# Splitting the low half of each weight block between GpSimd and VectorE, with GpSimd's transfers begun by SyncE

## What was changed

GpSimd computes columns 384 to 1023 of each `w_lo` and VectorE columns 0 to 383. TensorE and the loads into `raw` now wait for both (`lo_ready` and `lo_ready2`). All transfers that GpSimd began are begun by SyncE, in one order with the weight loads: the small inputs and the first eight modulation blocks come ahead of the first weight blocks, and later modulation blocks alternate with weight blocks.

```diff
+LOW = 384
...
                 n = base + RING * i + j
                 ge(sp, lo_ready, n - RING + 1)
+                ge(sp, lo_ready2, n - RING + 1)
                 sp.dma_start(raw[:, j, :], src(l, RING * i + j)).then_inc(raw_in[j], 16)
+
+            def mod_load(l, n, ring, here, s, used):
+
+                ge(sp, mod_used, used)
+                sp.dma_start(ring[:, s, :], ada[l, n]).then_inc(here[s], 16)
+
+            sp.dma_start(con[:], consts).then_inc(small_in, 16)
+            sp.dma_start(vec[:], vectors).then_inc(small_in, 16)
+            sp.dma_start(cond[:], c.partition_broadcast(P)).then_inc(c_in, 16)
+            sp.dma_start(rs[:, 0, :].bitcast(I32), positions.partition_broadcast(P)).then_inc(pos_in, 16)
+            sp.dma_start(xT[:], x).then_inc(x_in, 16)
+            for n in range(MOD_SLOTS):
+                mod_load(0, n, mod_ring0, mod_in0, n, 0)
+            for j in range(RING):
+                load(lambda l, m: win[l, m], 0, j, 0, 0)
+            for n in range(MOD_SLOTS, MOD_FIRST):
+                mod_load(0, n, mod_ring0, mod_in0, n % MOD_SLOTS, n - MOD_SLOTS + 1)
...
+                    if q == 0 and l == 0:
+                        with sp.Fori(1, (N_MOD - MOD_FIRST) // RING) as i:
+                            for j in range(RING):
+                                mod_load(0, MOD_FIRST + RING * i + j - 2, mod_ring1, mod_in1, j % 2,
+                                         MOD_FIRST + RING * i + j - 2 - 1)
+                                load(src, i, j, base, l)
...
+                        def both(i):
+                            for j in range(RING):
+                                load(src, i, j, base, l)
+                                if j % 2:
+                                    mod_load(1, 2 * i + j // 2, mod_ring1, mod_in1, j // 2, N_MOD + 2 * i + j // 2 - 1)
...
         @block.gpsimd
         def _(pool):
-            pool.dma_start(con[:], consts).then_inc(small_in, 16)
...
+            def low(n, j):
+
+                pool.wait_ge(hi_ready, n + 1)
+                nc.gpsimd.tensor_tensor(w_lo[:, j % 2, LOW:D], raw[:, j, LOW:D], w_hi[:, j % 2, LOW:D].bitcast(F32),
+                                        ALU.subtract).then_inc(lo_ready2, 1)
+
+            with pool.Fori(0, DEPTH * N_BLOCKS // RING) as i:
+                for j in range(RING):
+                    low(RING * i + j, j)
...
             def low(n, j):
 
                 dve.wait_ge(hi_ready, n + 1)
-                tt(w_lo[:, j % 2, :], raw[:, j, :], w_hi[:, j % 2, :].bitcast(F32), ALU.subtract).then_inc(lo_ready, 1)
+                tt(w_lo[:, j % 2, 0:LOW], raw[:, j, 0:LOW], w_hi[:, j % 2, 0:LOW].bitcast(F32),
+                   ALU.subtract).then_inc(lo_ready, 1)
...
                 pe.wait_ge(lo_ready, n + 1)
+                pe.wait_ge(lo_ready2, n + 1)
```

More of the change, by code:

```diff
@@ L217, in build @@
         raw_in = [sem(f"raw_in{s}") for s in range(RING)]
-        hi_ready, lo_ready, block_done, out_taken = map(sem, ("hi_ready", "lo_ready", "block_done", "out_taken"))
+        hi_ready, lo_ready, lo_ready2, block_done, out_taken = map(sem, (
+            "hi_ready", "lo_ready", "lo_ready2", "block_done", "out_taken"))
         small_in, x_in, c_in, pos_in = map(sem, ("small_in", "x_in", "c_in", "pos_in"))
@@ L262, in load @@
                 ge(sp, lo_ready, n - RING + 1)
+                ge(sp, lo_ready2, n - RING + 1)
                 sp.dma_start(raw[:, j, :], src(l, RING * i + j)).then_inc(raw_in[j], 16)
+            def mod_load(l, n, ring, here, s, used):
[12 more added lines that the diff above has]
+                mod_load(0, n, mod_ring0, mod_in0, n % MOD_SLOTS, n - MOD_SLOTS + 1)
+            for s in range(2):
+                mod_load(0, MOD_FIRST + s, mod_ring1, mod_in1, s, 0)
+            sp.wait_ge(trig_made, 1)
+            sp.dma_start(trig_dram, words(W_TRIG, 4 * SEQ)).then_inc(trig_out, 16)
             srcs = [(N_WIN, lambda l, m: win[l, m]), (N_WOUT, lambda l, m: wout[l, m]),
@@ L268, in _ @@
                 base = l * N_BLOCKS
-                for count, src in srcs:
+                for q, (count, src) in enumerate(srcs):
                     first = 0
-                    if base == 0:
+                    if q == 0:
+                        if l:
+                            for j in range(RING):
+                                load(src, 0, j, base, l)
+                            sp.wait_ge(y_done, l)
+                            sp.wait_ge(trig_out, 16)
+                            sp.dma_start(words(W_TRIG, 4 * SEQ), trig_dram).then_inc(trig_in, 16)
+                        sp.dma_start(words(W_DECAY, RH * DW), decay).then_inc(tables_in, 16)
+                        sp.dma_start(mask_t, mask).then_inc(tables_in, 16)
+                        first = 1
+                    if q == 0 and l == 0:
[4 more added lines that the diff above has]
+                                load(src, i, j, base, l)
+                        for j in range(2):
+                            mod_load(0, N_MOD - 2 + j, mod_ring1, mod_in1, j, N_MOD - 2 + j - 1)
+                        first = (N_MOD - MOD_FIRST) // RING
+                    if q == 4 and l + 1 < DEPTH:
+                        def both(i):
[3 more added lines that the diff above has]
+                                    mod_load(1, 2 * i + j // 2, mod_ring1, mod_in1, j // 2, N_MOD + 2 * i + j // 2 - 1)
                         for j in range(RING):
                             load(src, 0, j, base, l)
-                        first = 1
+                        sp.wait_ge(gate_used, (l + 1) * N_GATE)
+                        for s in range(2):
+                            mod_load(1, s, mod_ring1, mod_in1, s, 0)
+                        with sp.Fori(1, N_MOD // 2) as i:
+                            both(i)
+                        first = N_MOD // 2
                     with sp.Fori(first, count // RING) as i:
@@ L277, in _ @@
                             load(src, i, j, base, l)
+                    if q == 1:
+                        sp.wait_ge(att_out, TB * (l + 1))
+                        sp.dma_start(words(W_KT, 2 * PH * NKEYS), keys[l]).then_inc(keys_in, 16)
                     base += count
```

## What the kernel has to compute

```python
D_MODEL, SEQ, DEPTH, PEER_HEADS, PEER_NKEYS, PEER_TOPK = 1024, 256, 2, 8, 128, 16   # all float32
for l in range(DEPTH):
    mod = silu(c) @ ada_w[l] + ada_b[l]                     # 1024 x 6144
    sh1, sc1, g1, sh2, sc2, g2 = jnp.split(mod, 6, axis=-1)
    h = rmsnorm(x, norm1_g[l]) * (1.0 + sc1[:, None]) + sh1[:, None]
    # token_mixer: h @ w_in (1024 x 6656), retention, sliding-window attention, gates, merged @ w_out
    x = x + g1[:, None] * token_mixer(h, positions, w_in[l], ret_gn_g[l], sinks[l], w_out[l])
    h = rmsnorm(x, norm2_g[l]) * (1.0 + sc2[:, None]) + sh2[:, None]
    # peer: q = h @ wq, top 16 of 128 x 128 product keys for each of 8 heads, softmax gates,
    # sum over the chosen experts of gelu(h . u[e]) * gate * v[e]   (u, v: 16384 x 1024)
    x = x + g2[:, None] * peer(h, peer_wq[l], peer_k1[l], peer_k2[l], peer_u[l], peer_v[l])
return rmsnorm(x, final_g)
```

## The kernel as it stood

| what | value |
|---|---|
| median of 3 runs | 2453.64 us (2452.59 to 2454.14) |
| the profiled execution | 2454.29 us, span 2452.1 us |
| TensorE busy | 2226.6 us (91%) |
| VectorE busy | 1722.3 us (70%) |
| ScalarE busy | 1335.4 us (54%) |
| GpSimd busy | 57.8 us (2%), the issue of DMAs |
| mean granted TensorE clock | 0.973 |
| SyncE's DMA queue | 349.22 MB, 43.3% of 16 engines' span |
| GpSimd's DMA queue | 59.02 MB, 7.1% |
| chain that ended last | TensorE 81%, VectorE 12%, issue 2%, ScalarE 2%, DMA 1% |

### Its profile

One profiled execution on the slowest core, in us unless ns is written; L12 is line 12 of the kernel. 1 busy time (PEld: TensorE's weight loads), 2 busy tenths in 40 slices (PEclk: granted clock), 3 DMA queues, 4 the chain that ended last, 5 costly groups with the idle time before them and its releaser, 6 DMA issues.

```text
span 2452.1 us, 44513 instructions
## 1 busy us (share of the span) xinstructions
PE 2226.6 (91%) x14848; PEld 2023.5 (83%) x14848; DVE 1722.3 (70%) x3060; ACT 1335.4 (54%) x2216; POOL 57.8 (2%) x113
## 2 busy tenths in 40 slices
PE   1999979999997689999969996999999967999997
PEld 1988879999997578888868896999999955888885
DVE  6877547888746988877654665488885499566665
ACT  2336536666666755454533473566666666545453
POOL 2110000000000000100000000000000000000000
PEclk8999989999999999999979998999999999999998
DMA  7864534555452058887533343455554500555552
GB/s 277 265 215 137 164 120 154 174 180 178 163 172 93 0 172 287 291 288 254 191 124 122 116 147 106 155 176 181 178 179 162 179 1 17 190 195 190 195 191 91
DMA packets 111066, 409.04 MB, mean 167 GB/s; under 512 B 12384, under 2 KB 12400, under 8 KB 110240
## 3 DMA queue, kind: packets, MB, share of 16 engines
q1 hardware_dynamic: 95760, 349.22, 43.3%
q0 software_dynamic: 15248, 59.02, 7.1%
HBM read 406.62 MB, written 1.57 MB: 166 GB/s over the span
## 4 chain that ended last, share of the span: by engine, by line
PE 81%; DVE 12%; issue 2%; ACT 2%; DMA 1%; DVEq 0%; ACTq 0%; POOL 0%; POOLq 0%
PE ps L1173 28%; PE ps L922 16%; PE ps L926 15%; PE ps L923 15%; DVE h_hi L854 3%; DVE hot L854 2%; DVE big L862 1%; PE ps L1099 1%; PE ps L1030 1%; PE ps L940 1%; DMA hot<-in_ada 1%; DVE big L527 1%; PE ps L1154 1%; PE ps L1130 1%; DVE w_lo L522 1%
## 5 line engine op out<-in xcount | busy, mean ns | idle before, releaser
L522 DVE TENSOR_TENSOR w_lo<-raw,w_hi 128x1024 fp32r<-128x1024 f32 x664 | 811.0, 1222 | 377.4 <-ACT w_hi L335 353.1
L335 ACT CAST w_hi<-raw 128x1024 fp32r<-128x1024 f32 x664 | 695.3, 1047 | 552.5 <-PE ps L926 516.6
L922 PE MATMUL ps<-h_hi,w_hi 128*128 128x256 f32 x3136 | 791.8, 290 | 66.7 <-DVE h_lo L591 64.9
L923 PE MATMUL ps<-h_lo,w_hi 128*128 128x256 f32 x3136 | 775.3, 285 | 0.0
L922 PEld LDWEIGHTS ps<-h_hi,w_hi 128*128 128x128 f32 x3136 | 605.8, 193 | 92.5 <-issue 40.5
L923 PEld LDWEIGHTS ps<-h_lo,w_hi 128*128 128x128 f32 x3136 | 606.6, 193 | 0.9 <-issue 0.5
L926 PE MATMUL ps<-h_hi,w_lo 128*128 128x256 f32 x3136 | 442.1, 284 | 3.1 <-DVE w_lo L522 3.1
L926 PEld LDWEIGHTS ps<-h_hi,w_lo 128*128 128x128 f32 x3136 | 406.6, 193 | 3.9 <-DVE w_lo L522 3.9
L491 ACT CAST p_hi<-big 128x256 fp32r (+1 forms) x256 | 103.8, 406 | 351.1 <-PE ps L1173 346.1
L1173 PE MATMUL ps<-w_hi,p_hi 128*128 128x512 f32 x1024 | 273.9, 389 | 3.7 <-ACT p_hi L491 3.7
L1173 PE MATMUL ps<-w_hi,p_lo 128*128 128x512 f32 x1024 | 273.7, 389 | 0.0
(11 more groups left out here) (165 smaller groups left out, 1542.9 us busy)
## 6 DMA issues: line engine op xcount, KB each, us to landing
raw<-in_u SPq DMA_DIRECT2D x256, 512.0 KB, 3.4
raw<-in_v SPq DMA_DIRECT2D x256, 512.0 KB, 3.5
raw<-in_win SPq DMA_DIRECT2D x104, 512.0 KB, 3.5
hot<-in_ada POOLq DMA_DIRECT2D x80, 512.0 KB, 4.8
raw<-in_wq SPq DMA_DIRECT2D x32, 512.0 KB, 3.5
big<-in_ada POOLq DMA_DIRECT2D x16, 512.0 KB, 9.1
raw<-in_wout SPq DMA_DIRECT2D x16, 512.0 KB, 3.6
big<-in_decay POOLq DMA_DIRECT2D x2, 1536.0 KB, 6.9
```

The lines of the kernel that those rows point to most:

```text
L335: nc.scalar.copy(w_hi[:, j % 2, :], raw[:, j, :]).then_inc(hi_ready, 1)
L522: tt(w_lo[:, j % 2, :], raw[:, j, :], w_hi[:, j % 2, :].bitcast(F32), ALU.subtract).then_inc(lo_ready, 1)
L922: mm(o, w, h_hi[:, k, :], start=(k == 0), stop=False)
L923: mm(o, w, h_lo[:, k, :], start=False, stop=False)
```

## Forecast, written ahead of the run

TensorE was taken to set the pace. Some 26 us lost in layer 0's modulated output blocks, 3 to 8 us relief elsewhere and nothing for the transfers gave about 20 us slower: 2473 us, range 2447 to 2489.

## Measured

Slower: a run takes 1.4% more time than it did.

The changed kernel takes 2487.87 us (median of 4 runs, 2486.03 to 2490.18), beside 2453.74 us for the kernel before: a ratio of 1.014, 95% interval 1.0123 to 1.0158. It is 34 us slower. The profiled execution took 2486.03 us, with a span of 2484.2 us.

A forecast was written before the change was run, and what follows sets the result against it.

The forecast's parts named there:

- The engines' times add: Layer 0 output blocks with modulation: if both engines can't read two SBUF tensors together, times add; some 26 us lost.
- GpSimd's length: GpSimd's subtraction of 640 columns: 1.4 us, taken at half of VectorE's speed; 0.8 us at VectorE's slope.
- The stage: Layer 0 output blocks with modulation: two need 6.0 us against TensorE's 5.44; 0.27 us a block, some 26 over 96.
- Beginning all transfers from one queue I take as worth nothing: Starting every transfer from one queue was claimed to change the time by nothing either way.
- A relief of 3 to 8 us elsewhere: VectorE's shorter share saves some 0.7 us at four or five seams, up to about 5 in the first input projection.
- Elsewhere the sum fits: Outside layer 0's modulated output blocks, the added engine times fit; at 385 to 660, VectorE loses 0.66 us of work.
- GpSimd hides in a block when alone: In an output block of 2.72 us, GpSimd's 1.4 us alone stays hidden.

## Looking back

### Why the prediction was right, and where it missed

The forecast was 2473 us, between 2447 and 2489; 2487.87 lies 1 us inside. The mechanism and the size of its largest term held. Two smaller terms missed, in opposite directions, and that they partly cancelled is luck: had the moved transfers been worth nothing, as forecast, the time would have passed the range. As runs on both sides show them, the terms are about +26 us in the v blocks of layer 0 (2487.87 against 2461.5 us with GpSimd's part given back there), -5.5 us for the moved transfers and +12 us elsewhere; forecast were +26, 0 and -3 to -8.

The main cause: VectorE and GpSimd do not run operations at the same time when both read from SBUF, VectorE two tensors of it, so in the v blocks of layer 0, where VectorE also has the modulation, the two engines' times add up to more than TensorE's. With GpSimd's part given back for these blocks alone, everything else of the change kept, the stage fell from 374.4 to 349.7 us, the length it had before, and the kernel's loss from 34 us to 6.4 us.

- **The engines' times add.** The prediction took this as its likeliest case, and it held. Operations on one engine last until the other's ends, down to a one-column subtraction of 1.23 us. The Trainium skill, SBUF — State Buffer, "SBUF: two separate sides", says that whichever starts first has the shared ports for the whole instruction and the other fully blocks; the trace agrees, with the 1.25 us of the two-column addition, which lasts 0.16 us where GpSimd computes nothing. The same page has it that a GpSimd instruction which only writes does not contend with VectorE's second input; a kernel in which GpSimd filled its 640 columns with zeros instead of subtracting agrees, as fills of 0.63 us ran within modulation products that stayed at 1.22 us. The prediction named two-input operations only. In that same kernel casts with one SBUF input went from 174 to 850 ns beside the fills, and in the changed kernel 16-element integer operations with one input went from 175 to 882 ns on average.
- **GpSimd's length.** It was put at 1.4 us for 640 columns from VectorE's slope at half speed. Half of VectorE's speed on 640 columns, with the fixed 0.16 us of the same slope, would be 1.49. Unhindered it is 1.53 us at the least, against 0.83 us for 640 columns on VectorE when the split was moved to give it that many, 1.85 times as much. The Trainium skill, GPSIMD Engine Reference, "Elementwise", has 1.96 for an addition of 2048 columns; the runs agree within 6%.
- **The stage.** Two blocks were to need 6.0 us, and 26 us were to be lost over 96 blocks. Measured: 5.95 us (half of the 11.89 us after which the pattern of four blocks returns) and 24.6 us. That the first agrees so closely is in part luck. By the spacing of starts in the trace, the times that exclude each other are 0.48, 0.34 and 1.14 us on VectorE and 1.43 us on GpSimd, so two blocks have 2 x (0.48 + 0.34 + 1.43) + 1.14 = 5.64 us of them (an estimate from these rows), and some 0.3 us are idle time of VectorE. The prediction counted whole lengths on VectorE, which overlap by some 0.08 us at each operation, and no idle time.
- **"Beginning all transfers from one queue I take as worth nothing."** This step missed. With the transfers moved alone the kernel took 2449.63 us beside 2455.08, a gain of 5.5 us (interval 3.4 to 8.1). In the two traces it lies ahead of the v blocks of layer 0 (876.3 against 881.2 us at their start), but such starts differ by as much between traces of the same code.
- **A relief of 3 to 8 us elsewhere.** This was the step that made the forecast too low: 20 us slower, where 34 were measured. The relief seems to exist, but only without the exclusion. With GpSimd filling its columns with zeros instead of computing them the kernel took 2441.04 us in its one run, 8.6 less than with the transfers moved alone. With GpSimd reading it turned into a loss: with the v blocks of layer 0 given back the kernel was still at 2461.5 us, some 12 us above the 2449.63 of the moved transfers alone.
- **"Elsewhere the sum fits."** As a rate it does: between 385 and 660 us TensorE stayed busy for 273.80 us, though VectorE's busy time rose from 242.65 to 258.93 us and its own part of the subtraction had shrunk. What the rate does not show is single operations on the path. At the end of the input projections the lines of the subtraction that feeds w_out read, in the changed kernel (min/median/max in ns):

```profile
L728 DVE TENSOR_TENSOR h_lo<-big,h_hi x6: 686/1376/2075, 280.8 to 1509.8; 128x512 fp32r<-128x512 f32 x6
```

  Before, all six lasted 684 to 694 ns. That such operations make up the 12 us is argued from their lengths; how it divides over them was not isolated.
- **GpSimd hides in a block when alone.** The prediction said so, and it rules out that GpSimd is simply too late: TensorE waited for GpSimd's part 1.3 us in all, and for `p_lo`, which GpSimd has no part in, 16.9 us. In the v blocks of layer 1, which have no modulation beside them, the same GpSimd operations cost TensorE nothing (busy 348.00 of 348 us).

### What to carry to other kernels

Before giving GpSimd a share of VectorE's elementwise work, add up, for the tightest stage, the time of every VectorE operation with two SBUF inputs, of its copies and casts, and GpSimd's time for its share; here, where the sum passed the period of the engine that sets the pace, the move cost about the difference in each period, however idle GpSimd had looked. Small operations on the path are stretched too, so leave room beyond the sum. If two changes come together, as a split of work and a move of queues here, measure them apart: the moved transfers alone gave 5.5 us, and the split added to them took some 38. (The split without the move was not run.)

### What the runs showed that was not expected

A GpSimd operation of one column lasted 1.23 us beside a VectorE operation of 1.22 us, and 0.20 us where it met none, so the length of a GpSimd operation in a trace is not its cost. A GpSimd fill of 640 columns took 0.63 us and left VectorE's two-input operations alone, but VectorE's small casts waited for it, 850 ns instead of 174. VectorE's search for maxima did not: 0.42 us beside a fill. Moving the modulation transfers from GpSimd's queue to SyncE's brought their median time to landing from 4.8 to 3.6 us, while that of the first projection's weight blocks rose from 3.5 to 4.1 us.
